# The wait on the landing three pieces back, left at the last 40 of 174 weight pieces

### What does this kernel compute?

```python
D_MODEL = 2048; SEQ = 256; DEPTH = 1
D_FF = ((8 * D_MODEL + 3 * 256 - 1) // (3 * 256)) * 256      # 5632

def reference(x, norm1_w, w_in, ..., w_out, norm2_w, w_gate, w_up, w_down):
    h = x
    for l in range(DEPTH):
        u = rms_norm(h, norm1_w[l]).astype(dtype)
        proj = jnp.matmul(u, w_in[l]).astype(jnp.float32)
        mq, mk, mv, mo, mi, mf, aq, ak, av = jnp.split(proj, split_points, axis=-1)
        ...
        hm = mlstm_chunkwise(...)          # 4 heads, gated matrix memory
        ...
        ha = ...                           # 8 heads, three dilated windows
        mix = jnp.concatenate([hm, ha], axis=-1).astype(dtype)
        h = h + jnp.matmul(mix, w_out[l])
        u2 = rms_norm(h, norm2_w[l]).astype(dtype)
        ff = jax.nn.silu(jnp.matmul(u2, w_gate[l])) * jnp.matmul(u2, w_up[l])
        h = h + jnp.matmul(ff, w_down[l])
    return h.astype(dtype)
```

### What does the change do?

The constant PACED_FROM goes from 16 to 134. The wait on the landing of the piece three back stands before pieces 134 to 173 and no longer before pieces 16 to 133, where only the wait on the slot is left. Nothing else differs.

```diff
-PACED_FROM, PACED_BY = 16, 3
+PACED_FROM, PACED_BY = 134, 3
```

### Where does the old version spend its time?

How to read it: one execution, slowest core, us unless ns; L and a number is a source line. 1 busy time by engine, 2 the same in 40 slices (tenths; PEclk the granted TensorE clock), 3 DMA queues, 4 the chain that set the end, 5 groups by cost and what they waited for, 6 DMA issues and landing times.

```text
span 558.9 us, 7319 instructions; the slowest of 8 cores (554.8 to 558.9 us)
## 1 busy us (share of the span) xinstructions
PE 454.9 (81%) x3090; PEld 252.2 (45%) x3090; DVE 112.8 (20%) x231; ACT 102.3 (18%) x188; POOL 32.6 (6%) x50
## 2 busy tenths in 40 slices
PE   0999999999999999999999667666666666666665
PEld 0999677878777857444333122212121222112112
DVE  1951744567253000220000000000000000000001
ACT  2851632443432212111000000000000000000001
POOL 1373000110010000020000000000000000000000
PEclk9999999999999999999999998999999999999999
DMA  7999999999999999999999999999999999999995
GB/s 232 333 341 347 340 339 320 342 335 338 342 347 337 330 349 339 341 332 325 347 342 335 342 337 339 339 341 336 345 340 337 338 333 338 332 344 339 344 342 189
DMA packets 26416, 185.69 MB, mean 332 GB/s; under 512 B 3088, under 2 KB 3600, under 8 KB 3984
## 3 DMA queue, kind: packets, MB, share of 16 engines
q1 hardware_dynamic: 26160, 185.16, 97.4%
q10 hardware_dynamic: 224, 0.07, 0.1%
HBM read 184.96 MB, written 0.26 MB: 331 GB/s over the span
## 4 chain that ended last, share of the span: by engine, by line
DMA 97%; PE 2%; ACT 0%; issue 0%; DVE 0%; SPq 0%; ACTq 0%
DMA raw<-weights 25%; DMA raw_late<-weights 23%; DMA raw_x<-weights 23%; DMA raw_b<-weights 12%; DMA area_a<-weights 8%; DMA raw_own<-weights 4%; DMA area_c<-weights 2%; PE bank L824 1%; PE bank L825 0%; PE bank L826 0%; PE bank L855 0%; PE bank L846 0%; ACT w_split L606 0%; DVE w_split L1268 0%; ACT w_split L617 0%
## 5 line engine op out<-in xcount | busy, mean ns | idle before, releaser
L855 PE MATMUL bank<-raw_late,area_c 128*64 128x512 f32 x272 | 66.4, 609 | 26.5 <-DMA raw_late<-weights 26.5
L855 PE MATMUL bank<-raw_x,area_c 128*64 128x512 f32 x200 | 48.9, 607 | 14.4 <-DMA raw_x<-weights 14.4
L1548 DVE COPY area_e<-bank 128x512 f32<-128x512 f32 x11 | 7.6, 692 | 261.7 <-PE bank L855 261.7
L855 PE MATMUL bank<-raw,area_c 128*64 128x512 f32 x160 | 38.4, 601 | 16.9 <-DMA raw<-weights 16.9
L802 ACT ACTIVATE area_e<-bank 128x512 f32<-128x512 f32 x11 | 6.6, 598 | 245.1 <-PE bank L855 245.1
L855 PEld LDWEIGHTS bank<-raw_late,area_c 128*64 128x64 f32 x272 | 18.3, 137 | 68.1 <-issue 40.9
L855 PE MATMUL bank<-raw_b,area_c 128*64 128x512 f32 x120 | 29.4, 601 | 13.4 <-DMA raw_b<-weights 13.4
L855 PEld LDWEIGHTS bank<-raw_x,area_c 128*64 128x64 f32 x200 | 13.2, 139 | 43.6 <-issue 21.6
L824 PE MATMUL bank<-u_store,w_split 128*128 128x256 f32 x64 | 19.2, 300 | 13.6 <-DVE w_split L1268 13.6
L855 PEld LDWEIGHTS bank<-raw,area_c 128*64 128x64 f32 x160 | 10.4, 136 | 41.6 <-issue 22.2
L855 PE MATMUL bank<-area_a,area_c 128*64 128x512 f32 x80 | 19.3, 601 | 9.2 <-DMA area_a<-weights 9.2
(11 more groups left out here) (260 smaller groups left out, 638.1 us busy)
## 6 DMA issues: line engine op xcount, KB each, us to landing
raw_x<-weights SPq DMA_DIRECT2D x45, 1024.0 KB, 9.3
raw<-weights SPq DMA_DIRECT2D x40, 1024.0 KB, 9.2
raw_late<-weights SPq DMA_DIRECT2D x39, 1024.0 KB, 9.2
raw_b<-weights SPq DMA_DIRECT2D x27, 1024.0 KB, 9.4
area_a<-weights SPq DMA_DIRECT2D x14, 1024.0 KB, 9.2
raw_own<-weights SPq DMA_DIRECT2D x7, 1024.0 KB, 9.3
raw_x<-xw SPq DMA_DIRECT2D x2, 1024.0 KB, 11.9
area_c<-weights SPq DMA_DIRECT2D x1, 1024.0 KB, 9.5
```

Of the source, the lines that this page charges most:

```text
L855: mm = pe.matmul(ps[T * k:T * k + T, :], tile(k), w[:, k, :], start=start and T * k >= added, stop=stop, skip_group_check=added > 0)
L1548: dve.tensor_copy(up_sb, bank[ffn_bank(g, 1)][:, :]).then_inc(up_copied, 1)
```

### How long did it take before?

| | before |
|---|---|
| time, median of 3 runs | 563.17 us |
| the profiled execution's own time | 560.61 us |
| its span, slowest core (core 5) | 558.9 us |
| spans of the cores | 554.8 to 558.9 us |
| TensorE busy | 454.9 us (81%) |
| DMA packets | 185.69 MB, mean 332 GB/s |
| DMA in the chain that ended last | 97% |

### What happened to the run time?

Run time stayed within half a per cent, up by 0.28%.

The changed kernel takes 564.38 us (median), the kernel before in the same comparison 562.79 us: a ratio of 1.0028, 95% interval 1.002 to 1.0036, or 1.6 us more (1.1 to 2.0 by the interval). The profiled execution of the changed kernel took 565.79 us, near the longest of its own times (566.27 us), and that of the kernel before 560.61 us, under all 22 of the comparison (561.89 us at least). So the difference of the two traces, 5 us, is more than the change costs.

What follows compares the result with a forecast made beforehand. The prediction took the kernel to be bound by its weight stream where the change acts. 563.17 us minus about 0.5 for a fuller queue plus about 0.5 for bringing engines back in step gave 563.2 us, range 560.5 to 568.5.

Steps and rivals of the forecast that it cites:

- The weight stream sets the end: After 310 us TensorE has slack, 80.64 us busy in 120, so the end is set by when the 185 MB are through.
- Waiting of SyncE isn't idle time of the DMA engines: Over roughly 370 us with the wait, DMA share is 0.99 to 1.00; under 4 us, probably well under 1 us, could return.
- Minus 0.5 us for a fuller queue: Before piece 134, a deeper queue gains about 0.5 us; an early deep-queue stretch moved 341 GB/s against 339 and 340.
- Plus 0.5 us for bringing the engines back in step: At piece 134, about 430 us, where the wait returns, bringing the engines back in step costs about 0.5 us.
- The likeliest case: Whole kernel: time within 0.2% of the kernel before, chance 0.42.
- the 0.33 for slower by over 0.2%: Whole kernel: slower than the kernel before by over 0.2%, chance 0.33.
- The strongest way to the other side, 568 us: Over 118 pieces engines drift several pieces apart; fast ones idle at full slots and piece 134, costing one and a half pieces.

### Why was the prediction right, and which step was off?

**The main cause.** Without the wait the 16 DMA engines of a core drift apart. From the first to the last engine a piece took 2.6 us to land with the wait, and 7.2 us after 118 pieces without it. The slowest engine, by which alone a piece counts as landed, then lags the mean by 3.9 instead of 1.7 us. When the wait comes back at piece 134, the engines that are ahead find nothing to do until the slowest has caught up. On the slowest core the first engine was done with all that had been issued, up to piece 133, at 425.0 us, and SyncE could issue piece 134 only at 428.8 us, when the last engine was done with piece 131. There the DMA engines were busy 63% of 425 to 430 us and moved 239 GB/s, against 99% and 336 GB/s before. Over 415 to 445 us the cores moved 319 GB/s on average instead of 339, which is 1.8 us of their stream (1.3 us in a second trace), and the kernel lost 1.6 us (1.25 us in a second comparison). Of the 1.8 us some 1.1 us are idle engines (a DMA share of 0.96 instead of 1.00 over these 30 us); the rest is a lower rate at a full share, which no run explains. Over 24 cores of three traces each us of lag ahead of piece 134 delayed the mean landing behind it by 1.0 us (correlation 0.89). With no wait anywhere there is no such dip (340 GB/s), the lag is 4.4 us at the last pieces, and the kernel was still slower than before: by 1.4 us in the medians, 0.9 us by the ratio (1.0016, 1.0003 to 1.0029) and 1.4 us, give or take 0.15 us, in the mean of the cores' spans. That this cost is the lag, paid at the end, fits the traces but is argued.

**The weight stream sets the end: right.** TensorE was busy 77.2 of the 120 us from 310 us on and waited for landings, as before, and the time that was lost is found in the stream.

**Waiting of SyncE isn't idle time of the DMA engines, so taking the wait away frees almost nothing: right.** SyncE's waits for one ring fell from 108.0 to 21.6 us and other waits took their place, 141.4 us on TensorE's use of the slots alone; from 57 to 415 us the DMA share was 0.99 to 1.00 on the cores before and is 1.00 after.

**Minus 0.5 us for a fuller queue: not there.** From 57 to 415 us the cores moved 338.1 and 338.8 GB/s in the two traces of the changed kernel and 339.3 in that of the kernel before. The estimate came from 341 GB/s in one early stretch with a deep queue; that is within scatter, for the same stretch, with a queue no less deep, moved 335 GB/s on core 7 of the changed kernel. Whether the small difference the other way is real can't be told from one trace of the kernel before; a kernel that kept the wait at these pieces and left it out only behind them moved 338.0, so the difference lies within scatter.

**Plus 0.5 us for bringing the engines back in step: this is the step that failed, by its size.** It was 1.3 to 1.8 us. With this term about three times as large, and nothing on the other side to cancel it, the sum gives 1.3 to 1.8 us more than before instead of no change, and 1.6 us were measured. The likeliest case, within 0.2% (chance 0.42), did not come; the 0.33 for slower by over 0.2% did, if closely, at 0.28%. The 564.38 us lie inside the range of 560.5 to 568.5 us, but a range of 8 us would have held every kernel measured here, so that says little for the sum: that its two terms were small was right, that they cancel was not.

**The strongest way to the other side, 568 us: the right mechanism, too large.** It took the engines to drift by several pieces and to cost one and a half. The spread grew by 4.6 us, on average one and a half pieces of 3.1 us, but what is paid is the lag of the slowest behind the mean, which grew by 2.2 us, under one piece. It also had fast engines idle at full slots; that wasn't seen, the DMA share was 1.00 on every core of its trace from 57 to 415 us. Its other half, fast engines that stand idle at piece 134 while the slowest catches up, is what happened.

**What stays open.** The 4.4 us of lag at the end of the kernel without any wait, 2.8 us more than before, cost 0.9 to 1.4 us in the time, and the kernel with the wait at pieces 16 to 133 only, 0.3 us (an interval that holds zero) for about 1.1 us more lag; why the end takes less than the lag isn't known. Nor is it known why the engines drift apart at all. A wait at every sixteenth piece held the spread at 3.1 to 4.1 us and took 1.15 us more than the kernel before (ratio 1.0026, 1.0013 to 1.004), with dips at its stops (280 GB/s over 5 us on one core). So a wait at every piece holds the engines together at no cost that shows, and a wait at every sixteenth was no better than none up to piece 134; why the first is free wasn't tried apart. All these costs are of 0.1 to 0.3%, and the kernels without the full wait can't be ranked among each other by their times.

### What carries over to other kernels?

Where a stream of large DMAs bounds the kernel, look not only at the busy share of the DMA engines but at how far apart they land one piece: what counts is the slowest, and its lag is paid where all must have arrived before more is issued, and by these runs probably in part at the end too. A wait on the landing three pieces back, at every piece, kept the spread at 2.6 us and cost nothing that shows; five back let it grow to 5.7 us. If the wait is dropped for a stretch, the bill is at most about the growth of the lag (2.2 us of lag for 1.6 us here), collected where the wait comes back; eight isolated waits in between didn't make it smaller.

### What did the runs show of the hardware?

- The 16 DMA engines of a core drift apart without a wait between them: from 2.6 to 7.2 us over 118 pieces of 1 MB, to 8.0 us at the end of the stream, and also with only five pieces under way (5.7 us at pieces 128 to 132).
- When some of the engines have nothing to do, the others speed up only a little. At 425 to 430 us core 7 had 63% of its engine time busy and moved 239 GB/s; the rate per busy engine is 239 / 0.63 = 379 GB/s in terms of all 16, against 336 / 0.99 = 339 GB/s in step, 12% more, while 37% of the engine time was idle. So the faster rate of the busy ones made up for only a part.
- After that stop the rate stayed low although the engines were busy again: 293 and 305 GB/s at shares of 1.01 and 0.99, for 435 to 445 us on core 7, against 333 and 326 before. No run here tells why. Of the bytes that core missed from 425 to 445 us, (339 - 239) + (339 - 300) + (339 - 293) + (339 - 305) GB/s over 5 us each, 1.1 MB, the last two stretches have over a third.
- From 57 to 415 us every core moved 335 to 340 GB/s, with three pieces under way or with about nine. The Trainium skill, "HBM Reference", section "Specifications (TRN2)", has two cores share the bandwidth of one HBM domain, with an effective 358 GB/s for each. The measured rates lie 5 to 6% under that figure; no run here had one core of a pair alone.
